# The attention output projection in two column halves, and a later query split

### Which function is being tuned?

```python
score = jnp.einsum('bths,bth->bts', jax.nn.relu(dots), wi_t)
score = jnp.where(admissible[None], score, -jnp.inf)
_, idx = lax.top_k(score, top_k)          # 256 keys
k_sel = jax.vmap(lambda kb, ib: kb[ib])(k, idx)
v_sel = jax.vmap(lambda vb, ib: vb[ib])(v, idx)
logits = jnp.einsum('btngd,btknd->btngk', q_t, k_sel) * (HEAD_DIM ** -0.5)
p = jax.nn.softmax(logits, axis=-1)
o = jnp.einsum('btngk,btknd->btngd', p, v_sel)
...
return out @ w_out                        # then h = h + mix
```

### What was edited?

The output of a tile is computed in two halves of 512 columns. The first half stays in step 3 of the next tile, and the second half runs in step 9. Each half takes a turn of the score banks, uses one bank of it, and has its own residual add. The square of the finished row (ScalarE) moves from step 5 to step 11, and the high part of the queries of the tile after (`q_to_high`), which hung on the same constant, moves from step 7 to step 12.

```diff
-        WO_LAG = 3
-        SQ_LAG = 5
+        WO_LAG = (3, 9)
+        SQ_LAG = 11
...
-            if s >= H and s % H == WO_LAG:
-                qk_order.append(("wo", s // H - 1))
+            for b in range(2):
+                if s >= H and s % H == WO_LAG[b]:
+                    qk_order.append((("wo", b), s // H - 1))
...
-                    sp.wait_ge(qk_used, qk_no[("wo", i - 2)] + 1)
+                    sp.wait_ge(qk_used, qk_no[(("wo", 1), i - 2)] + 1)
...
-                if s >= H and s < NS - H and s % H == SQ_LAG + 2:
+                if s >= H and s < NS - H and s % H == SQ_LAG + 1:
                     q_to_high(s // H + 1)
...
-            def output(i):
-                no = qk_no[("wo", i)]
+            def output(i, b):
+                no = qk_no[(("wo", b), i)]
                 pe.wait_ge(qk_used, no - 1)
                 pe.wait_ge(t_copied, t_no[("o", i)] + 1)
-                for b in range(2):
-                    for k in range(KT):
-                        last = pe.matmul(ps[:, 2 * (no % 2) + b, :], oT[:, k, :], w_out[:, k, b * HALF:(b + 1) * HALF],
-                                         start=(k == 0), stop=(k == KT - 1))
+                for k in range(KT):
+                    last = pe.matmul(ps[:, 2 * (no % 2), :], oT[:, k, :], w_out[:, k, b * HALF:(b + 1) * HALF],
+                                     start=(k == 0), stop=(k == KT - 1))
                 last.then_inc(qk_done, 1)
...
-                dve.tensor_tensor(h[:, i, :], ps[:, b:b + 2, :].rearrange("p b n -> p (b n)"), resid[i % 2], ALU.add).then_inc(qk_used, 1)
+                cols = slice(b * HALF, (b + 1) * HALF)
+                dve.tensor_tensor(h[:, i, cols], ps[:, 2 * (no % 2), :], resid[i % 2][:, cols], ALU.add).then_inc(qk_used, 1)
...
-                if s >= H and s % H == WO_LAG:
-                    output(s // H - 1)
+                for b in range(2):
+                    if s >= H and s % H == WO_LAG[b]:
+                        output(s // H - 1, b)
```

More of the change, by code:

```diff
@@ L791, in attention_block @@
         NS = T * H
-        WO_LAG = 3
-        SQ_LAG = 5
+        WO_LAG = (3, 9)
+        SQ_LAG = 11
         qk_order, t_order = [("qk", 0), ("qk", 1)], []
-        for s in range(NS + WO_LAG + 1):
+        for s in range(NS + WO_LAG[1] + 1):
             if s + 2 < NS:
@@ L1040, in _ @@
                     i = s // H - 1
-                    act.wait_ge(qk_used, qk_no[("wo", i)] + 1)
+                    act.wait_ge(qk_used, qk_no[(("wo", 1), i)] + 1)
                     if i >= 1:
@@ L1222, in _ @@
                     turn(("o", s // H - 1), otok, KT)
-                if s >= H and s % H == WO_LAG:
-                    if s // H == 1:
-                        pe.wait_ge(wout_loaded, 16)
-                    output(s // H - 1)
+                for b in range(2):
+                    if s >= H and s % H == WO_LAG[b]:
+                        if s // H == 1:
+                            pe.wait_ge(wout_loaded, 16)
+                        output(s // H - 1, b)
         @block.vector
@@ L1357, in masked, with output @@
                                          -float(HD) ** -0.5, 3e38, ALU.add, ALU.min, mins[:, s % H:s % H + 1]).then_inc(qk_used, 1)
-            def output(i):
-                no = qk_no[("wo", i)]
+            def output(i, b):
+                no = qk_no[(("wo", b), i)]
                 dve.wait_ge(qk_done, no + 1)
                 dve.wait_ge(resid_loaded[i % 2], 16 * (i // 2 + 1))
-                b = 2 * (no % 2)
-                dve.tensor_tensor(h[:, i, :], ps[:, b:b + 2, :].rearrange("p b n -> p (b n)"), resid[i % 2], ALU.add).then_inc(qk_used, 1)
+                cols = slice(b * HALF, (b + 1) * HALF)
+                dve.tensor_tensor(h[:, i, cols], ps[:, 2 * (no % 2), :], resid[i % 2][:, cols], ALU.add).then_inc(qk_used, 1)
             dve.wait_ge(qT_ready, 2 * T)
```

### Where does the old version spend its time?

How to read it: one execution, slowest core, us unless ns; L and a number is a source line. 1 busy time by engine, 2 the same in 40 slices (tenths; PEclk the granted TensorE clock), 3 DMA queues, 4 the chain that set the end, 5 groups by cost and what they waited for, 6 DMA issues and landing times. The chain is left out here.

```text
span 2633.1 us, 30332 instructions
## 1 busy us (share of the span) xinstructions
PE 2308.4 (88%) x10346; PEld 1709.9 (65%) x10346; DVE 2056.8 (78%) x2555; ACT 1485.1 (56%) x1915; POOL 385.6 (15%) x326
## 2 busy tenths in 40 slices
PE   7999596799999999399995888989948999999990
PEld 4444285688888887355443567777746888888870
DVE  5999845799999987538998477775268999999875
ACT  2444642688888877126122345444316888888871
POOL 0888400100000000201211001000001000000002
PEclk9999797899999999699996889998968999999995
DMA  9200012999999998720002000000077999999985
GB/s 312 74 1 3 8 41 101 368 401 400 402 400 402 401 401 311 259 75 1 0 0 96 17 25 17 17 17 9 1 260 273 400 399 402 400 401 402 401 308 200
DMA packets 230372, 553.07 MB, mean 210 GB/s; under 512 B 15417, under 2 KB 31873, under 8 KB 230048
## 3 DMA queue, kind: packets, MB, share of 16 engines
q1 hardware_dynamic: 211120, 499.61, 50.4%
q0 software_dynamic: 13824, 50.34, 5.1%
q10 hardware_dynamic: 5344, 2.03, 0.3%
HBM read 497.42 MB, written 58.20 MB: 211 GB/s over the span
## 5 line engine op out<-in xcount | busy, mean ns | idle before, releaser
L1868 DVE TENSOR_TENSOR m_ring_low<-ring,m_hw 128x1024 fp32r<-128x1024 f32 x384 | 455.2, 1222 | 39.9 <-ACT m_hw L1602 37.2
L2550 DVE TENSOR_TENSOR m_ring_low<-ring,m_hw 128x1024 fp32r<-128x1024 f32 x384 | 455.2, 1222 | 39.4 <-ACT m_hw L2217 36.7
L1602 ACT ACTIVATE m_hw<-ring 128x1024 fp32r<-128x1024 f32 x384 | 398.6, 1059 | 97.2 <-PE ps L93 71.5
L2217 ACT ACTIVATE m_hw<-ring 128x1024 fp32r<-128x1024 f32 x384 | 398.8, 1059 | 89.8 <-PE ps L93 72.1
L91 PE MATMUL ps<-m_hw,m_xhl 128*128 128x512 f32 x1024 | 411.0, 401 | 8.4 <-DVE m_xhl L2566 4.2
L93 PE MATMUL ps<-m_hw,m_xhl 128*128 128x512 f32 x1024 | 405.6, 396 | 0.0
L92 PE MATMUL ps<-m_ring_low,m_xhl 128*128 128x512 f32 x1024 | 404.8, 395 | 0.0
L463 PE MATMUL ps<-c_hnT,ring 128*128 128x512 f32 x512 | 224.4, 599 | 5.1 <-DMA ring<-in_conv_w_in_dram 3.7
L91 PEld LDWEIGHTS ps<-m_hw,m_xhl 128*128 128x128 f32 x1024 | 193.7, 189 | 52.4 <-DVE m_xhl L2566 4.8
L93 PEld LDWEIGHTS ps<-m_hw,m_xhl 128*128 128x128 f32 x1024 | 193.6, 189 | 45.8
L92 PEld LDWEIGHTS ps<-m_ring_low,m_xhl 128*128 128x128 f32 x1024 | 193.6, 189 | 43.5
(11 more groups left out here) (345 smaller groups left out, 3610.5 us busy)
## 6 DMA issues: line engine op xcount, KB each, us to landing
ring<-in_moe_w_gate_dram SPq DMA_DIRECT2D x64, 2048.0 KB, 17.1
ring<-in_moe_w_up_dram SPq DMA_DIRECT2D x64, 2048.0 KB, 17.2
ring<-in_moe_w_down_dram SPq DMA_DIRECT2D x64, 2048.0 KB, 16.1
y_dram<-m_y SPq DMA_DIRECT2D x32, 512.0 KB, 14.6
y_dram<-m_hr SPq DMA_DIRECT2D x32, 512.0 KB, 14.6
ring<-in_conv_w_in_dram SPq DMA_DIRECT2D x16, 512.0 KB, 7.4
ring<-in_attn_w_in_dram SPq DMA_DIRECT2D x4, 2048.0 KB, 25.6
y_dram<-in_x_dram SPq DMA_DIRECT2D x15, 512.0 KB, 20.6
```

Source lines behind the costliest of these rows:

```text
L1602: act.activation(hw[:, at % AHEAD, :], src, ACT.Copy).then_inc(high, 1)
L1868: dve.tensor_tensor(lowp(u, q), raw(u, q), hw[:, at % AHEAD, :].bitcast(F32), ALU.subtract).then_inc(low, 1)
L2217: act.activation(hw[:, at % AHEAD, :], src, ACT.Copy).then_inc(high, 1)
L2550: dve.tensor_tensor(lowp(u, q), raw(u, q), hw[:, at % AHEAD, :].bitcast(F32), ALU.subtract).then_inc(low, 1)
```

### What were the times without the change?

| | before |
|---|---|
| median of 3 runs | 2633.67 us (2626.57 to 2635.62) |
| profiled execution, its own time | 2635.38 us |
| span of its profile | 2633.1 us |
| TensorE busy | 2308.4 us (88%) |
| VectorE busy | 2056.8 us (78%) |
| ScalarE busy | 1485.1 us (56%) |
| GpSimd busy | 385.6 us (15%) |
| mean granted TensorE clock | 0.925 of full |
| VectorE idle at L1365, waiting for L1206 | 116.7 us, 8 times |

### What was expected?

VectorE was taken to set the pace in the attention head loop while it searches for the top keys, with TensorE one or two heads ahead. 2633.7 + 56 (later query copy) - 11 (halves) = 2679 us, range 2662 to 2695.

### What happened to the run time?

The kernel now needs 2.2% more time.

The changed kernel takes 2687.91 us (median of 4, 2683.41 to 2690.55) against 2630.12 us for the kernel before (4 runs, 2625.47 to 2635.62): a ratio of 1.0217, with a 95% interval of 1.0189 to 1.0245. That is 57.8 us more. The profiled execution has a span of 2681.7 us, 48.6 us over that of the kernel before, at a mean granted clock of 0.921 (0.925 before).

The account below looks back on a forecast made before the run.

Parts of the forecast that it names:

- 56 us lost to the later query copy: Score matmuls opening tiles 2 to 7: the copy at head 12 makes them wait, 9.3 us each, 56 us.
- 11 us won by the halves: Output projection: two halves overlap more, 10 us over six blocks inside the searches and 1 us at the end.
- The chain from ScalarE over GpSimd and two transfers: Query split behind the high-part copy: 2.1 us ScalarE, 4.81 us GpSimd, two transfers, about 11.2 us.
- the 1.7 us: Projection blocks inside the searches: TensorE's head start counts twice with halves, about 1.7 us for each of six.
- at the end: After the last tile: the first residual add runs under the second half, 1 us won.
- The way to the other side: Second half before a new tile: both engines come late, hiding the chain, about 2622 us; faster by over 0.3%: chance 0.05.

### Why the forecast held, and which of its terms were off

The forecast was 2679 us (2662 to 2695), from two terms: 56 us lost to the later query copy and 11 us won by the halves. Measured were 2687.91 us against 2630.12, 57.8 us more where 45 were forecast.

**The main cause: the query copy moved from step 7 to step 12.** This was forecast, and the runs show it both ways. With only this copy put back to step 7 the changed kernel took 2642.64 us, so 45 us of the 57.8 were gone. With only this copy moved to step 12 in the kernel before, that kernel went from 2624.7 to 2693.97 us. The chain from ScalarE over GpSimd and two transfers to the first scores of a tile was forecast at 11.2 us and took 11.3 (1607.24 to 1618.53). It used to start seven heads before the new tile's scores in the order of the instructions; now ScalarE starts it at about the time when TensorE asks for the result. In six tiles TensorE stood still 63.4 us in all. The Trainium skill, page "DMA: Bandwidth & Descriptors", section "Rules for kernel authors", advises to issue a DMA early and to wait for it late; the change did the opposite to a transfer it was not about, and the trace agrees with the rule (63.4 us of waits with two steps of lead, 18.6 with four, 0.3 with nine).

**Its size is not one number: 56 us forecast, 45 to 69 measured.** In the kernel with one block the later copy cost 69 us (ratio 1.0258, 1.0218 to 1.0298). In the kernel with halves it cost 45 us, counted from the copy at step 7, and 56 us, counted from the copy at step 5 (2687.91 against 2642.64 and 2631.45). The profiled executions of the two kernels with one block differ by 62.3 us (spans of 2695.4 and 2633.1 us); the other 7 us are that the trace of the kernel before is of an execution 10.7 us above its median, and the other trace of one 3.7 us above. The forecast counted the wait of VectorE for the first scores, 9.3 us in each of six tiles, and that part came out: its wait for scores grew by 56.7 us there. What it put at nothing is how TensorE comes back, for which VectorE waited 7.5 us more before the reciprocals. The changed kernel's busy time by stretch, before, in and after one wait, with the granted clock third from the end, and TensorE's rows just before the wait:

```profile
1595.00:1607.00 12.00, 9.38 (x58) 6.96 (x57) 9.77 (x17) 4.71 (x10) 0.00 (x0) 1.00 0.14 44
1607.00:1618.50 11.50, 0.92 (x5) 0.73 (x5) 2.35 (x5) 3.75 (x7) 4.67 (x2) 0.50 0.18 46
1618.50:1630.50 12.00, 11.97 (x50) 11.39 (x51) 6.17 (x11) 3.52 (x7) 0.00 (x0) 0.50 0.01 1
```

```profile
1600.69 0.50 PE L1178 MATMUL ps<-a_K_high,a_Q_hl 128*128 128x512 f32 x1 [0.17 <-DVE a_mins L1357]
...
1606.07 0.63 PE L1187 MATMUL ps<-ident,ring 128*128 128x128 f32 x4 [1.73 <-ACT ring L1027]
...
1606.54 1.38 PE L1197 MATMUL ps<-a_V,ring 128*128 128x64 f32 x8
```

For 12 us after the wait TensorE is busy for 11.97 of them, at half the clock (1.2 GHz): a score pass of 512 keys takes 0.77 us there against 0.50 at 1600.69, and the passes of one head follow those of the head before after 3.75 us (1618.53, 1622.27, 1626.02), where VectorE's pace had been 2.93 (1600.69, 1603.62). The clock was at 0.50 already from 1607.0, while TensorE still multiplied, until 1607.92; so its fall was not the work of the long wait. VectorE, idle 10.66 us for the first scores, then idles again for the next ones (0.82 us) and before the reciprocals:

```profile
1630.32 0.25 DVE L1376 RECIPROCAL a_rinvs<-a_rsum 128x16 f32<-128x16 f32 x1 [3.37 <-issue]
```

The Trainium skill, page "TensorE: Matmul & The Clock Gate", section "What's actually happening", says that the throttled clock is the default and that activity releases it. The trace agrees in kind: the granted clock is 1.00 again from 1630.9 to 1633.0, behind 12 us of which TensorE was busy for 11.97. What the slow stretches cost in time was not run apart; that they cause the added waits is argued from these rows.

**The gain of the halves is the term that failed: 11 us forecast, none measured.** The forecast said that TensorE's head start at the projection (by how much it starts the block before VectorE comes to it), put at 1.7 us, would count twice in six tiles. With the halves kept and the query copy at step 5, early enough for every reader, the kernel took 2631.45 us, 1.0023 (1.0004 to 1.0042) of the kernel before: 7 us more, not 11 less. With the copy at step 7 it was 18 us more (14 by the ratio of 1.0053). The step that failed is the 1.7 us. The forecast had read one block, with a head start of 1.26 us, and took more than that for all six. In the trace of the kernel before the head start is 1.95 us in one tile, 1.26 in another and at most 0.11 in the other four: 3.3 us in all, against the 10 us forecast. Four of the six, with the block of the second one, where the wait stands in brackets and every block lasts 13.95 us:

```profile
1516.87 1.23 DVE L1365 TENSOR_TENSOR h<-ps,ring 128x1024 f32<-128x1024 f32 x1 [14.17 <-PE ps L1206]
...
1555.23 13.95 PE L1206 MATMUL ps<-ring 128*128 128x512 f32 x32
...
1569.22 1.23 DVE L1365 TENSOR_TENSOR h<-ps,ring 128x1024 f32<-128x1024 f32 x1 [12.04 <-PE ps L1206]
...
1692.91 1.23 DVE L1365 TENSOR_TENSOR h<-ps,ring 128x1024 f32<-128x1024 f32 x1 [13.88 <-PE ps L1206]
...
1765.82 1.22 DVE L1365 TENSOR_TENSOR h<-ps,ring 128x1024 f32<-128x1024 f32 x1 [14.07 <-PE ps L1206]
```

In three of these four VectorE waits about as long as the block lasts: there is no head start. Over the six tiles with searches the waits add up to 82.4 us before (15.55, 14.17, 12.04, 12.73, 13.88, 14.07), and to 85.7 us over the twelve halves with the copy at step 5. Splitting a block that its reader waits out from the first moment gives two blocks that it waits out, and some halves took longer than the 7.09 us of full clock (8.00, 8.93 and 7.61 us with the copy at step 5). Only at the end did the forecast of this term hold in kind: after the last tile, from the reciprocal to the end of the last add, it was 21.8 us (1890.85 to 1912.68) and is 20.2 us (1941.15 to 1961.36), as the first add runs under the second half.

**The sum was nearer than its terms, and that is in part luck.** Taken in the order halves, then late copy, the halves cost 18 us where 11 were to be won, and the later copy then cost 45 us where 56 were forecast: two errors of opposite sign (18 and 45 are 63 us, counted from 2624.7 us, the median of the kernel before in that comparison, which was 2630.12 in the first). Taken in the other order, the later copy cost 69 us and the halves after it may win a little, since the ratio is 1.0217 with halves and 1.0258 with the block, and TensorE's waits for the transfers are 63.4 against 69.8 us; but those intervals overlap, so this stays open. The two parts of the change do not simply add up. Open too is whether the halves cost more with the copy at step 7 than at step 5: the trace shows the second half in part at half clock and 139.4 us of waits against 119.6, while the times (1.0053 and 1.0023, with overlapping intervals) do not tell the two apart. How much of it is the later square of the row, which all kernels with halves share, was not run apart either.

**The way to the other side**, that the second half would make both engines late enough to hide the chain and leave about 2622 us, did not come about. Between step 9 and step 12 TensorE is again as far ahead as its score banks let it: the pass at 1600.69 waits for VectorE to free one.

### What carries over to other kernels?

When a constant moves, look for everything that hangs on it, and for each such operation write down the chain behind it and who reads its end: a copy that is off the critical path with seven heads of lead is on it with two. Here that was most of a loss of 57.8 us. Price a gain from overlap on all instances of a wait, not on one; the reader's wait beside the block's own length says at once whether there is anything to win. And look at what an operation that holds ScalarE for 2 us does to a long TensorE block right behind it: the trace showed 8.62 us in place of 7.09, though the times did not separate the two placements.

### What did the hardware show that was not expected?

TensorE's granted clock fell to 0.50 at 1607.0 us in the changed kernel, 0.9 us before the long wait, when the longest idle stretch of the 12 us before had been 1.73 us and TensorE had been busy for 9.38 of them. It stayed there through the wait of 10.61 us and for 12 us more, although TensorE was busy for 11.97 of these, in small matmuls of scores, transposes and values. With the copy at step 7, an idle stretch of only 2.72 us, after 14 us at a clock of 1.00, came with the same fall: the granted clock is 1.00 from 1635.0 to 1637.0, 0.76 from 1637.0 to 1638.3 and 0.50 for the next 4.7 us, in which TensorE was busy throughout. In this loop a short wait of TensorE can cost more than its own length.
